# Pairwise sums of squares on Pool, and inputs laid out by piece, in a hybrid attention block

## What was changed

The eight squares of a segment go through a ring of four bfloat16 tiles. Pool adds squares 0 to 3 into one bfloat16 tile and squares 4 to 6 into another, in five additions with a float32 accumulator between; TensorE adds up these two and the eighth square, with 3 matmuls in place of 8. The host lays out x, the modulation weights and the first projection weights so that a partition's part of a piece is contiguous in DRAM (16 KB for x, 32 KB for a modulation piece of 1024 columns), and the first four modulation pieces are brought by two requests of 1024 columns. The later modulation pieces and the strips of x for the later stages are cut from the same layout.

```diff
             def tail_ones(q, sg, pb):
                 w = sg[q][1]
-                for kc in range(8):
-                    pe.wait_ge(sem["sq_tail"], at("sq_tail", "mlp" if sg is tail_segs else "mix", q, kc))
-                    ins = mm(PS(pb)[:, 0:w], ones_bf, sqt[:, kc, 0:w], kc == 0, kc == 7)
-                ins.then_inc(sem["sum_tail"], tick("sum_tail", "mlp" if sg is tail_segs else "mix", q))
+                which = "mlp" if sg is tail_segs else "mix"
+                for hf in range(2):
+                    pe.wait_ge(sem["sq_add"], at("sq_add", which, q, (3, 6)[hf]))
+                    mm(PS(pb)[:, 0:w], ones_bf, sqh[hf][:, 0:w], hf == 0, False)
+                pe.wait_ge(sem["sq_tail"], at("sq_tail", which, q, 7))
+                mm(PS(pb)[:, 0:w], ones_bf, sqt[3][:, 0:w], False, True).then_inc(
+                    sem["sum_tail"], tick("sum_tail", which, q))
...
+            def sq_add(which, q, m, w):
+                prev = tail_before(which, q)
+                pool.wait_ge(sem["sq_tail"], at("sq_tail", which, q, m))
...
+                out = sqh[0] if m == 3 else sqh[1] if m == 6 else sqacc
+                pool.tensor_tensor(out=out[:, 0:w], in0=a[:, 0:w], in1=sqt[m % 4][:, 0:w], op=ALU.add).then_inc(
+                    sem["sq_add"], tick("sq_add", which, q, m))
+            for q in range(4):
+                for m in (1, 2, 3, 5, 6):
+                    sq_add("mix", q, m, 512)
...
             def x_load(i):
                 own, g = SEQ[i]
-                src = (xo_d if own else xs_d).rearrange("(kc p) n -> p kc n", p=128)[:, :, 512 * g:512 * g + 512]
+                src = (xo_d if own else xs_d)[g].rearrange("p (kc n) -> p kc n", kc=8)
...
             def ada0_load(i):
-                src = adaw_d.rearrange("(kc p) n -> p kc n", p=128)[:, :, 512 * i:512 * i + 512]
-                pool.dma_start(out=ada0[i], in_=src).then_inc(sem["ada0_%d" % i], 16)
+                pool.dma_start(out=adap[i // 2], in_=adaw_d[i // 2].rearrange("p (kc n) -> p kc n", kc=8)).then_inc(
+                    sem["ada0_%d" % (i // 2)], 16)
...
-            for i in (2, 3):
-                ada0_load(i)
+            ada0_load(2)
...
             x_load(0)
-            for i in (0, 1):
-                ada0_load(i)
+            ada0_load(0)
...
-            load("wkvx", wkvxf, win_d.rearrange("(kc p) n -> p kc n", p=128)[:, :, 0:QC + KVC])
+            load("wkvx", wkvxf, wkvx_d.rearrange("p (kc n) -> p kc n", kc=8))
```

More of the change, by code:

```diff
@@ L226, in cols @@
         return w.rearrange("(kc p) n -> p kc n", p=128)[:, :, c0:c1]
[L227 to L230, removed]
+    pieces = [(("ada", i), [([8, 512], 0, adaw[i // 2].rearrange("p (kc n) -> p kc n", kc=8)[:, :, 512 * (i % 2):512 * (i % 2) + 512])]) for i in range(4, 12)]
+    pieces.append((("qs", 0), [([8, 512], 0, cols(win, 0, 512))]))
+    pieces.append((("kv",), [([8, 256], 0, cols(win, 1024, 1280))]))
+    pieces.append((("qs", 1), [([8, 512], 0, cols(win, 512, 1024))]))
     for m in range(8):
         pieces.append((("mix", m), [
-            ([8, 128], 0, cols(win, 1728 + 128 * m, 1728 + 128 * m + 128)),
-            ([8, 128], 1024, cols(win, 2752 + 128 * m, 2752 + 128 * m + 128)),
+            ([8, 128], 0, cols(win, 1280 + 128 * m, 1280 + 128 * m + 128)),
+            ([8, 128], 1024, cols(win, 2304 + 128 * m, 2304 + 128 * m + 128)),
             ([8, 128], 2048, cols(woswa, 128 * m, 128 * m + 128)),
@@ L260, in din @@
         return nc.dram_tensor(name, list(shape), dt, kind="ExternalInput").ap()
-    xo_d = din("xo", [D, T])
-    xs_d = din("xs", [D, T])
+    xo_d = din("xo", [4, 128, 8 * 512])
+    xs_d = din("xs", [4, 128, 8 * 512])
     ct_d = din("cT", [128, 8])
@@ L267, in build_program @@
     hv_d = din("hv", [128, 4])
-    adaw_d = din("ada_w", [D, 6 * D])
+    adaw_d = din("ada_w", [6, 128, 8 * 1024])
     adab_d = din("adabT", [128, 48])
     gains_d = din("gains", [128, 24])
-    win_d = din("win2", [D, 3776])
+    wkvx_d = din("wkvx", [128, 8 * (QC + KVC)])
+    win_d = din("win2", [D, 3776 - QC - KVC])
     wuq_d = din("wuq", [256, 1024])
@@ L366, in build_program @@
         wkvxf = V(AT["wkvxf"], F32, 8 * (KVC + QC), [8, KVC + QC])
-        ada0 = [V(AT["ada0"] + i * 8192, BF16, 8 * 512, [8, 512]) for i in range(4)]
+        adap = [V(AT["ada0"] + i * 16384, BF16, 8 * 1024, [8, 1024]) for i in range(2)]
+        ada0 = [adap[i // 2][:, :, 512 * (i % 2):512 * (i % 2) + 512] for i in range(4)]
         wtab = V(AT["wtab"], F32, 384)
@@ L423, in build_program @@
         ost = [V(AT["h2"] + i * 16384, F32, 8 * 512, [8, 512]) for i in range(2)]
-        sqt = V(AT["sqt"], BF16, 8 * 512, [8, 512])
+        sqt = [V(AT["sqt"] + i * 1024, BF16, 512) for i in range(4)]
+        sqacc = V(AT["sqt"] + 4096, F32, 512)
+        sqh = [V(AT["sqt"] + 6144 + i * 1024, BF16, 512) for i in range(2)]
         rst = [V(AT["rst"] + i * 2048, F32, 512) for i in range(2)]
@@ L449, in ff2_bank, with tail_before @@
             return 2 + it2 % 5 if hf == 3 else 4 + it2 % 3
+        def tail_before(which, q):
+            if q >= 1:
+                return which, q - 1
+            return None if which == "mix" else ("mix", 3)
         def acc_before():
@@ L581, in pe_program @@
             for i in (2, 3):
-                pe.wait_ge(sem["ada0_%d" % i], 16)
+                pe.wait_ge(sem["ada0_%d" % (i // 2)], 16)
                 if i == 3:
@@ L1632, in tail_sq @@
                 act.wait_ge(sem[name], at(name, *key))
-                if which == "mlp" or q >= 1:
-                    prev = ("mix", q - 1) if which == "mix" else (("mlp", q - 1) if q >= 1 else ("mix", 3))
+                prev = tail_before(which, q)
+                if m >= 4:
+                    act.wait_ge(sem["sq_add"], at("sq_add", which, q, (1, 1, 2, 3)[m - 4]))
+                elif prev and m == 3:
                     act.wait_ge(sem["sum_tail"], at("sum_tail", *prev))
-                act.activation(out=sqt[:, m, 0:w], in_=x1[:, m, c0:c0 + w], func=AF.Square).then_inc(
+                elif prev:
+                    act.wait_ge(sem["sq_add"], at("sq_add", *prev, (5, 5, 6)[m]))
+                act.activation(out=sqt[m % 4][:, 0:w], in_=x1[:, m, c0:c0 + w], func=AF.Square).then_inc(
                     sem["sq_tail"], tick("sq_tail", which, q, m))
@@ L1821, in pool_program @@
                     load((("mix", m + 3) if m < 5 else ("wo", m - 5) if m < 7 else ("ff1", 0, 0)))
+            def sq_add(which, q, m, w):
+                prev = tail_before(which, q)
+                pool.wait_ge(sem["sq_tail"], at("sq_tail", which, q, m))
+                if m in (1, 5):
+                    a = sqt[m - 1 - 4 * (m // 4)]
+                    if m == 1 and prev:
+                        pool.wait_ge(sem["sq_add"], at("sq_add", *prev, 6))
+                    elif m == 5:
+                        pool.wait_ge(sem["sq_add"], at("sq_add", which, q, 3))
+                else:
+                    a = sqacc
+                    pool.wait_ge(sem["sq_add"], at("sq_add", which, q, m - 1))
+                if m == 3 and prev:
+                    pool.wait_ge(sem["sum_tail"], at("sum_tail", *prev))
+                out = sqh[0] if m == 3 else sqh[1] if m == 6 else sqacc
[4 more added lines that the diff above has]
+                    sq_add("mix", q, m, 512)
             pool.wait_ge(sem["x1"], at("x1", 31))
@@ L1836, in pool_program @@
                         load(todo.pop(0))
+            for q in range(5):
+                for m in (1, 2, 3, 5, 6):
+                    sq_add("mlp", q, m, tail_segs[q][1])
         def sp_program(sp):
@@ L1880, in ho_load @@
                 kc, hc = n // 2, n % 2
-                sp.dma_start(out=xf[n % 2], in_=xo_d[128 * kc:128 * kc + 128, 1024 * hc:1024 * hc + 1024]).then_inc(
+                sp.dma_start(out=xf[n % 2].rearrange("p (g n) -> p g n", g=2),
+                             in_=xo_d[2 * hc:2 * hc + 2, :, 512 * kc:512 * kc + 512].rearrange("g p n -> p g n")).then_inc(
                     sem["xf%d" % (n % 2)], tick("xf%d" % (n % 2), n, by=16))
             def halo_load(kc):
-                src = xs_d[128 * kc:128 * kc + 128, :].rearrange("p (q a b) -> p q a b", a=2, b=128)[:, :, 0, :]
-                sp.dma_start(out=xh[kc % 2].rearrange("p (q b) -> p q b", b=128), in_=src).then_inc(
-                    sem["xh%d" % (kc % 2)], tick("xh%d" % (kc % 2), kc, by=16))
+                name = "xh%d" % (kc % 2)
+                for q in range(2):
+                    c0 = 512 * kc + 256 * q
+                    sp.dma_start(out=xh[kc % 2].rearrange("p (g q b) -> p q g b", g=4, b=128)[:, q, :, :],
+                                 in_=xs_d[:, :, c0:c0 + 128].rearrange("g p b -> p g b")).then_inc(
+                        sem[name], tick(name, kc, q, by=16))
+                also(name, kc)
             def xre_load(g):
                 sp.dma_start(out=xre[g % 2],
```

(14 more changed lines are left out.)

## What the kernel has to compute

```python
mod = jax.nn.silu(c) @ ada_w[l] + ada_b[l]                 # (B, 6D), D = 1024
sh1, sc1, ga1, sh2, sc2, ga2 = jnp.split(mod, 6, axis=-1)
h = modulate(rmsnorm(x, ln_mix_g[l]), sh1, sc1)            # h * (1 + sc1) + sh1
proj = h @ w_in[l]                                         # latents, local q/k/v, gates
...                                                        # two attentions, gated merge
x = x + ga1[:, None, :] * (merged @ w_o[l])
h = modulate(rmsnorm(x, ln_mlp_g[l]), sh2, sc2)            # norm 1 of the tail
u = jnp.square(jax.nn.relu(h @ w_ff1[l]))
x = x + ga2[:, None, :] * (u @ w_ff2[l])
return rmsnorm(x, ln_final_g)                              # norm 2 of the tail
```

## Baseline

| what | value |
|---|---|
| time, median of 3 runs | 1298.97 us (1298.56 to 1300.16) |
| the profiled execution's own time | 1299.12 us |
| its span on the slowest core | 1297.5 us |
| TensorE busy (matmul) | 1206.5 us, 93% of the span |
| VectorE / ScalarE / Pool busy | 676.5 / 633.7 / 221.1 us |
| chain that ended last: TensorE / VectorE / issue / transfers | 83% / 6% / 5% / 4% |
| packets of the casting (software) queue | 72640, 51.03 MB written |

### Its profile

How to read it: one execution, slowest core, us unless ns; L and a number is a source line. 1 busy time by engine, 2 the same in 40 slices (tenths; PEclk the granted TensorE clock), 3 DMA queues, 4 the chain that set the end, 5 groups by cost and what they waited for, 6 DMA issues and landing times.

```text
span 1297.5 us, 19906 instructions; the slowest of 8 cores (1293.6 to 1297.5 us)
## 1 busy us (share of the span) xinstructions
PE 1206.5 (93%) x6578; PEld 563.9 (43%) x6578; DVE 676.5 (52%) x985; ACT 633.7 (49%) x747; POOL 221.1 (17%) x181
## 2 busy tenths in 40 slices
PE   0589998999999999999999999999999999999997
PEld 0234444444444463333444444444444444444445
DVE  3279556556566327998322225654434443444367
ACT  1378877788788716998322225751023013103333
POOL 3131456120037101010533220100000000000000
PEclk9799999999999999999999999999999999999999
DMA  9993964140247203330638325195041223000015
GB/s 167 205 164 53 181 150 97 34 65 2 34 72 139 35 1 29 29 30 1 58 30 121 97 33 137 38 158 91 1 65 33 33 39 60 1 1 1 1 74 188
DMA packets 97505, 89.11 MB, mean 69 GB/s; under 512 B 37200, under 2 KB 83072, under 8 KB 97280
## 3 DMA queue, kind: packets, MB, share of 16 engines
q0 software_dynamic: 72640, 51.03, 29.8%
q1 hardware_dynamic: 24768, 36.81, 9.4%
HBM read 127.02 MB, written 8.41 MB: 104 GB/s over the span
## 4 chain that ended last, share of the span: by engine, by line
PE 83%; DVE 6%; issue 5%; DMA 4%; ACT 1%; POOL 0%; DVEq 0%; another core or an unknown queue 0%; ACTq 0%; POOLq 0%
PE psb L474 83%; DMA arena<-ada_w 4%; DVE arena L1011 1%; DVE arena L1143 1%; DVE arena L1008 1%; DVE arena L1218 1%; DVE arena L1217 1%; DVE arena L1145 0%; DVE arena L1014 0%; ACT arena L1540 0%; DVE arena L1224 0%; POOL arena L1721 0%; ACT arena L1428 0%; ACT arena L1582 0%
## 5 line engine op out<-in xcount | busy, mean ns | idle before, releaser
L474 PE MATMUL psb<-arena 128*128 128x512 bf16 (+5 forms) x6578 | 1206.5, 348 | 83.8 <-DMA arena<-ada_w 33.8
L474 PEld LDWEIGHTS psb<-arena 128*128 128x128 bf16 (+2 forms) x6578 | 563.9, 99 | 726.2 <-issue 185.3
L1540 ACT ACTIVATE arena<-psb 128x1536 bf16<-128x1536 f32 (+1 forms) x182 | 255.9, 1449 | 56.7 <-PE psb L474 54.5
L1011 DVE TENSOR_TENSOR arena<-arena 128x512 bf16<-128x512 f32 (+3 forms) x225 | 164.2, 730 | 142.9 <-ACT arena L1679 130.4
L1679 ACT ACTIVATE arena<-psb 128x512 f32<-128x512 f32 x128 | 76.4, 597 | 300.6 <-PE psb L474 298.8
L1011 DVE TENSOR_TENSOR arena<-psb,arena 128x512 f32<-128x512 f32 (+3 forms) x196 | 125.1, 655 | 177.7 <-PE psb L474 171.7
L1008 DVE SCALAR_TENSOR_TENSOR arena<-psb,arena 128x512 f32<-128x512 f32 (+1 forms) x168 | 121.9, 726 | 134.5 <-PE psb L474 133.9
L1625 ACT ACTIVATE arena<-psb,arena 128x512 f32<-128x512 f32 x48 | 33.0, 687 | 113.9 <-PE psb L474 113.9
L1636 ACT ACTIVATE arena<-arena 128x512 bf16<-128x512 f32 (+1 forms) x72 | 41.6, 580 | 53.2 <-DVE arena L1008 53.2
L1817 POOL TENSOR_TENSOR arena<-arena 128x512 bf16<-128x512 f32 x32 | 40.4, 1265 | 150.7 <-DVE arena L1011 150.7
L1597 ACT ACTIVATE arena<-psb 128x1024 bf16<-128x1024 f32 x64 | 62.0, 1021 | 7.9 <-PE psb L474 7.9
(11 more groups left out here) (70 smaller groups left out, 358.4 us busy)
## 6 DMA issues: line engine op xcount, KB each, us to landing
arena<-w_ff POOLq DMA_DIRECT2D x16, 1024.0 KB, 14.5
arena<-ada_w POOLq DMA_DIRECT2D x12, 1024.0 KB, 18.9
arena<-xo SPq DMA_DIRECT2D x16, 512.0 KB, 6.9
arena<-xo SPq DMA_DIRECT2D x4, 2048.0 KB, 8.2
out<-arena SPq DMA_DIRECT2D x12, 512.0 KB, 2.9
arena<-xo POOLq DMA_DIRECT2D x4, 1024.0 KB, 28.2
arena<-xs POOLq DMA_DIRECT2D x4, 1024.0 KB, 36.6
arena<-xs SPq DMA_DIRECT2D x8, 512.0 KB, 5.6
```

Source lines behind the costliest of these rows:

```text
L474: return pe.matmul(out, lhsT=lhsT, rhs=rhs, start=first, stop=last)
L1011: return dve.tensor_tensor(out=out, in0=in0, in1=in1, op=op)
L1540: act.activation(out=Pt[k % NP][:, 0:512 * nb], in_=psum_all[:, 512 * sb:512 * (sb + nb)], func=AF.Exp, scale=SC_MLA).then_inc(sem["exp"], ...
```

## Measured

The kernel now needs 1.5% more time.

The changed kernel takes 1318.86 us (median of 4 runs, 1318.12 to 1319.54) where the kernel before takes 1298.88 us: a ratio of 1.0152, 95% interval 1.0134 to 1.0169, 20.0 us slower. The profiled execution has a span of 1318.0 us on its slowest core.

What follows compares the result with a forecast made beforehand. The prediction took data waits to bound the start and TensorE the end. From 1299.0 us it took 7.5 for the tail and 5.5 for the start, giving 1286 us, range 1279 to 1294.

Steps and rivals of the forecast that it cites:

- The start: Kernel's wait for data, about 5 to 71 us: longer casting packets save a tenth of 48 us and later waits, 5.5 us.
- The strongest way to slower: At the start, long packets spread badly over 16 engines or lose a fifth of rate: some 10 us, 1302 us; slower 0.06.
- The tail: Segment norms in the TensorE chain: three matmuls instead of eight, 7 x 1.06 = 7.5 us gained.
- seven sums: Norms of four segments before the feed-forward part and first three after it, 1.06 us saved each; two last give nothing.
- no new wait: In the tail, Pool's five additions need 6.3 us of a segment's 13.6 us, so nothing waits newly for them.

## Afterwards

### Why the prediction was wrong

The main cause of the 20.0 us: the new layout turned Pool's casting packets of 1 KB into packets of 8 and 16 KB, and the small loads on SyncE's queue, which go through the same 16 transfer engines, had to let one such packet by for about every row (553 casting packets to 553 of SyncE's from 22.9 to 53.2 us). The 12 KB of `gains` took 37.2 us from issue to landing where they had taken 9.0, the first projection weights landed at 64.7 us where they had landed at 30.6, and the first projection started 29.3 us later. With a gap of 64 bytes behind every 512 columns in DRAM, which made the casting packets 1 KB again and kept the rest of the new start, the kernel took 1297.85 us against 1302.04 us of the kernel before (ratio 0.9970), the `gains` took 10.6 us and the weights landed at 24.0 us. With the long packets kept and the weights merely issued ahead of four loads of 24 KB in all, they landed 9.5 us sooner, and the ratio to the kernel before fell from 1.0152 to 1.0077.

The Trainium skill's page "DMA: Bandwidth & Descriptors", section "Queues, rings and completion order", says that each transfer engine goes round between the queues that have work and drains a whole packet of one before it turns to the next. The traces agree in kind: while the small loads moved, the two queues' packets went 700 casting to 692 of SyncE's beside short casting packets and 553 to 553 beside long ones, and `gains` took 9.0 us and 37.2. One for one is no rule for all sizes: with short casting packets and the weights in rows of 14 KB, 354 casting packets went by 137 of SyncE's queue between 16.0 and 23.5 us.

Point by point:

- **The start.** The prediction forecast a gain of 5.5 us, from the fixed part that longer packets save; the start cost 24.4 us, by the first square of the tail (778.2 us before, 802.6 after). That longer packets save something was right in kind: the casting queue's engine time per MB fell from 0.837 x 16 x 110 / 12.75 = 116 us to 0.653 x 16 x 110 / 11.70 = 98 us, and the second piece of x was there 14 us sooner. The step that failed is the one from there to the chain: it took the wait for the modulation pieces as the thing to shorten and priced the queue by itself, though the 16 engines were nearly full and a second queue fed by them carried what the first projection also needs. That queue's loads were on the trace of before, 9 us for 2 KB and 21.4 us for the weights, which landed 5.8 us before the first projection. In the changed kernel the projection starts 1.0 us behind the weights, so they had some 4.8 us of slack; they came 34.1 us later, and 34.1 - 4.8 = 29.3 us is what the projection lost.
- **The strongest way to slower** was named as long packets that spread badly or lose rate, for 1302 us. They lost no rate (98 engine-us per MB against 116); how they spread over the 16 engines the traces do not tell. They held up the other queue, which the prediction did not think of, and the price was more than the 10 us that it gave.
- **The tail.** The forecast was 7.5 us, seven sums of 1.06 us each, and "no new wait". With the tail alone changed the trace shows 4.5 us, that of the changed kernel 4.4 us. Six of the seven sums together gave what was forecast: 2.7 us from the first square to the first ReLU of the feed-forward part (60.5 us became 57.8, three sums), 1.5 us from there to the last ReLU (one sum), and 2.2 us from the last ReLU to the last square of the third 512-wide segment behind it (47.1 became 44.9, two sums), 6.4 us together. Behind that, in the two segments of 256 columns, 2.0 us were lost again. The ReLUs (first and last start) before, and after:

```profile
L1679 ACT ACTIVATE arena<-psb x128: 588/597/604, 838.7 to 1224.5; 128x512 f32<-128x512 f32 x128
```

```profile
L1696 ACT ACTIVATE arena<-psb x128: 587/597/603, 860.4 to 1244.7; 128x512 f32<-128x512 f32 x128
```

The first part of the loss is the seventh sum. It stands in TensorE's order in the first narrow segment. The last squares of the third wide and of the first narrow segment (start us first) before, and after:

```profile
1271.58 0.63 ACT L1636 ACTIVATE arena<-arena 128x512 bf16<-128x512 f32 x1 [1.10 <-DVE arena L1008]
...
1281.40 0.42 ACT L1636 ACTIVATE arena<-arena 128x256 bf16<-128x256 f32 x1 [0.64 <-DVE arena L1008]
```

```profile
1289.63 0.63 ACT L1653 ACTIVATE arena<-arena 128x512 bf16<-128x512 f32 x1 [1.10 <-DVE arena L1021]
...
1299.73 0.42 ACT L1653 ACTIVATE arena<-arena 128x256 bf16<-128x256 f32 x1 [0.63 <-DVE arena L1021]
```

The segment took 9.8 us before and 10.1 after: 0.3 us lost where a sum of 1.06 should have gone. VectorE set its pace already before. By form (count, busy us and mean ns of one) its groups in the last stretch were:

```profile
L1008 DVE SCALAR_TENSOR_TENSOR arena<-psb,arena 128x512 f32<-128x512 f32 x24 | 18.0, 751 | 18.3 <-PE psb L474 18.3
L1008 DVE SCALAR_TENSOR_TENSOR arena<-arena 128x512 f32<-128x512 f32 x24 | 17.6, 743 | 0.2 <-ACT arena L1650 0.2
L1008 DVE SCALAR_TENSOR_TENSOR arena<-psb,arena 128x256 f32<-128x256 f32 x16 | 7.7, 480 | 1.7 <-PE psb L474 1.3 <-issue 0.3
```

In the first narrow segment VectorE does 8 updates of 0.480 us and, for the segment before, 8 final scalings of 0.743 us: 9.8 us, the whole of it. A matmul saved on TensorE gives nothing there. After, with TensorE's narrow matmuls, and the wait that TensorE has between the two narrow segments:

```profile
L1021 DVE SCALAR_TENSOR_TENSOR arena<-arena 128x512 f32<-128x512 f32 x24 | 21.6, 910 | 0.2 <-ACT arena L1667 0.2
L1021 DVE SCALAR_TENSOR_TENSOR arena<-psb,arena 128x512 f32<-128x512 f32 x24 | 18.0, 750 | 13.5 <-PE psb L484 13.4
```

```profile
L484 PE MATMUL psb<-arena 128*128 128x256 bf16 x134 | 17.1, 290 | 4.2 <-POOL arena L1853 4.2
```

```profile
1300.12 8.33 PE L484 MATMUL psb<-arena 128*128 128x256 bf16 x59 [2.25 <-POOL arena L1853]
```

The final scaling, which reads two operands from SBUF, takes 910 ns in place of 743 while Pool adds squares beside it; the same operation with one operand from PSUM stayed at 750 ns. In the 512-wide segments VectorE has room for that. TensorE's narrow sums waited 4.2 us for Pool's additions, in place of 1.9 us for the squares before, so "no new wait" failed too. How the 0.3 us divide between the slower scaling and the longer way through Pool, no run separated.

The second part is TensorE's clock. On the profiled core the second narrow segment took 9.8 us (1299.73 to 1309.51) where it had taken 8.1 (1281.40 to 1289.52), and in it the granted clock was at the lower of its two levels, 1.2 GHz in place of 2.4, for 3.4 us (window, its length, busy us and counts of the engines, then the granted share of the clock, 0.50):

```profile
1300.40:1303.80 3.40, 3.40 (x17) 2.42 (x17) 2.06 (x5) 1.71 (x4) 0.06 (x1) 0.50 0.77 288
```

On core 5 of the same execution the clock did not fall there; the segment took 8.1 us as before, and from the first to the last square it was 505.2 us in place of 506.9:

```profile
L1653 ACT ACTIVATE arena<-arena x72: 401/631/633, 800.5 to 1305.7; 128x512 bf16<-128x512 f32 x56, 128x256 bf16<-128x256 f32 x16
```

So the fall cost 1.7 us, and without it the tail gains 6.1. It shows there on none of the eight cores of the kernel before, on seven of the changed kernel's eight, and on four of eight with the tail alone changed, the slowest core among them. Just ahead of it TensorE had stood still 2.25 us for Pool. That the new waits bring the fall on is argued from this order, not shown: core 5 waited 2.26 us and kept its clock. The sum is 6.4 - 0.3 - 1.7 = 4.4 us.

The Trainium skill's page "GPSIMD Engine Reference", section "1. Specifications", says that Pool shares its way into SBUF with VectorE and that they contend where VectorE's instruction has two SBUF inputs. The trace agrees: 910 against 743 ns for such instructions, and 750 against 751 for the one that reads PSUM.

### What to carry to other kernels

Before making one queue's packets longer, list what else is in flight on the same engines and how much slack each of those loads has: here the casting queue spent 15% less engine time on a megabyte, and a small load on the other queue took four times as long. Where a stream of long packets is wanted, bring what the first compute needs ahead of it (half of the loss went when the weights were issued earlier), or keep the packets short until it is there (all of it went). Before counting matmuls saved, ask of each tile which engine sets its pace: the six sums saved where TensorE did gave their 1.06 us each, the one where VectorE did gave nothing. Work moved to Pool was free only where VectorE had slack beside it, so look at the narrowest tiles at the end first.

### What the runs showed of the hardware that was not expected

- The time of a small load went with the length of another queue's packets: 12 KB took 9.0 us beside casting packets of 1 KB, 37.2 us beside packets of 8 and 16 KB, and 10.6 us with 1 KB again.
- While small loads moved, the two queues' packets went by about one for one, 700 to 692 with casting packets of 1 KB and 553 to 553 with those of 8 and 16 KB; by 16 engines that is 0.12 us and 0.88 us for a pair (estimates from the counts).
- With the first projection weights in long rows and the casting packets short, the 1792 KB took 15.7 us in place of 21.4, and the first piece of x came 2.1 us later than before on the profiled cores.
- In the same layout a gap of 64 bytes behind every 2 KB of a row undid the long packets (13136 in place of 1978) and with them the loss of 20 us.
- Beside Pool's additions VectorE's operations on two SBUF operands took 910 ns on average in place of 743.
- In the last narrow tiles TensorE's granted clock fell to 1.2 GHz for 3.4 us on seven of eight cores of the changed kernel, behind a wait of 2.25 us for Pool, and cost 1.7 us; on the eighth, with the same wait, it did not fall.
